# Casting half of layer two's feed-forward weights DRAM to DRAM, and convolving the sample by channel block

**Profiler page.** How to read it: one execution, slowest core, us unless ns; L and a number is a source line. 1 busy time by engine, 2 the same in 40 slices (tenths; PEclk the granted TensorE clock), 3 DMA queues, 4 the chain that set the end, 5 groups by cost and what they waited for, 6 DMA issues and landing times.

```text
span 1710.0 us, 28559 instructions; the slowest of 8 cores (1691.4 to 1710.0 us)
## 1 busy us (share of the span) xinstructions
PE 1505.8 (88%) x8680; PEld 831.0 (49%) x8680; DVE 984.0 (58%) x2066; ACT 634.8 (37%) x1169; POOL 172.9 (10%) x329
## 2 busy tenths in 40 slices
PE   3385999999999998889999969999999988868997
PEld 2253545454545554456565525555454444434554
DVE  2747756546575766756484734867485848262222
ACT  1123443414343434433435333343435343234234
POOL 2301111110000010000001111110002000000000
PEclk9676999999999999989999989999999999878999
DMA  9954499999955425883327999784334533325332
GB/s 177 189 105 179 123 214 223 233 248 205 197 175 192 165 99 167 262 266 127 130 87 185 228 219 231 171 285 168 129 137 147 198 136 108 123 91 195 126 112 86
DMA packets 99516, 292.21 MB, mean 171 GB/s; under 512 B 8614, under 2 KB 39338, under 8 KB 90538
## 3 DMA queue, kind: packets, MB, share of 16 engines
q1 hardware_dynamic: 49242, 191.55, 32.8%
q0 software_dynamic: 36048, 47.45, 20.1%
q10 hardware_dynamic: 14080, 51.39, 9.1%
HBM read 264.87 MB, written 79.76 MB: 202 GB/s over the span
## 4 chain that ended last, share of the span: by engine, by line
PE 65%; DMA 12%; DVE 9%; issue 8%; ACT 4%; POOL 1%; DVEq 0%; SPq 0%; another core or an unknown queue 0%; ACTq 0%; POOLq 0%
PE ps L602 23%; PE ps L587 19%; PE ps L472 8%; PE ps L555 7%; DMA W<-w_ff 5%; DVE acc L1012 4%; DMA Win<-w_in 2%; PE ps L492 2%; DMA x_d<-xF 2%; DVE xs L1050 1%; PE ps L564 1%; DMA W<-w2b 1%; DMA y<-xF 1%; PE ps L465 1%; PE ps L542 1%
## 5 line engine op out<-in xcount | busy, mean ns | idle before, releaser
L602 PE MATMUL ps<-W,ab 128*128 128x512 bf16 x2176 | 509.9, 387 | 24.8 <-DMA W<-w_ff 12.0
L1012 DVE SCALAR_TENSOR_TENSOR acc<-Greg,cA,acc 128x256 f32<-128x256 f32 (+1 forms) x1080 | 447.1, 468 | 3.1 <-DVE CX L936 2.4
L602 PEld LDWEIGHTS ps<-W,ab 128*128 128x128 bf16 x2176 | 212.7, 99 | 282.2 <-issue 55.6
L842 ACT ACTIVATE ab<-ps 128x512 bf16<-128x512 f32 (+1 forms) x320 | 170.3, 533 | 416.5 <-PE ps L587 369.2
L1078 DVE TENSOR_TENSOR xF<-ps,xF 128x512 f32<-128x512 f32 x272 | 185.5, 687 | 205.1 <-PE ps L602 204.7
L587 PE MATMUL ps<-h2B,W 128*128 128x320 bf16 (+1 forms) x1536 | 265.1, 329 | 9.1 <-ACT ab L842 9.1
L472 PE MATMUL ps<-hT,Win 128*128 128x256 bf16 (+1 forms) x2016 | 236.2, 275 | 37.5 <-DMA Win<-w_in 14.0
L587 PE MATMUL ps<-h2A,W 128*128 128x512 bf16 x1024 | 247.6, 394 | 8.7 <-DMA W<-w_ff 6.2
L472 PEld LDWEIGHTS ps<-hT,Win 128*128 128x128 bf16 x2016 | 194.0, 101 | 83.6 <-issue 45.4
L587 PEld LDWEIGHTS ps<-h2B,W 128*128 128x128 bf16 x1536 | 151.3, 99 | 107.4 <-issue 13.8
L830 ACT ACTIVATE ab<-ab 128x512 bf16<-128x512 bf16 (+1 forms) x320 | 176.3, 562 | 0.0
(11 more groups left out here) (127 smaller groups left out, 980.9 us busy)
## 6 DMA issues: line engine op xcount, KB each, us to landing
W<-w1b SPq DMA_DIRECT2D x48, 1024.0 KB, 5.6
W<-w2b SPq DMA_DIRECT2D x96, 512.0 KB, 5.7
x_d<-xB SPq DMA_DIRECT2D x34, 512.0 KB, 3.0
xF<-x_d ACTq DMA_DIRECT2D x34, 512.0 KB, 6.7
W<-w_ff POOLq DMA_DIRECT2D x16, 1024.0 KB, 21.8
W<-w_ff POOLq DMA_DIRECT2D x32, 512.0 KB, 20.0
w1b<-W SPq DMA_DIRECT2D x16, 1024.0 KB, 11.4
w2b<-W SPq DMA_DIRECT2D x32, 512.0 KB, 11.0
```

The costliest lines, as they stand in the source:

```text
L602: ins = h.matmul(ps[b][:], lhsT=ab[:, k, t * 128:(t + 1) * 128], rhs=w2slot(p, q, k)[:, hf * 512:(hf + 1) * 512], start=k == 0, stop=k == 7)
L842: h.activation(out=ab[:, j, o:o + n], in_=ps[unit_bank(key)][:, :n], func=AF.Relu).then_inc(*tick("a_rl", key))
L1012: ins = h.scalar_tensor_tensor(out=acc[:, c, :n], in0=gsrc(gg, c, k), scalar=bcw(l, k, c), in1=acc[:, c, :n], op0=ALU.mult, op1=ALU.add)
```

**Old kernel.**

| what | value |
|---|---|
| time, median of 3 runs | 1718.65 us (1714.06 to 1718.89) |
| the profiled execution's own time | 1711.62 us |
| its span, slowest core (4) | 1710.0 us (1691.4 to 1710.0 over the cores) |
| PE busy, share of the span | 1505.8 us, 88% |
| DVE busy | 984.0 us, 58% |
| DVE `acc` L1012 in the chain that ended last | 4% of the span |
| DMA `W<-w_ff` in the same chain | 5% of the span |
| layer one: sample's gated rows (`Greg` L919) start on DVE, then the first tap (L1008) | 690.10 and 690.77 us |
| layer one: TensorE's L542 for the sample starts | 715.84 us |

**Computes.**

```python
h = rmsnorm(x, norm1_g)
z = h @ w_in                                   # split into za_u, za_v, zb_a, zb_g, zc_b, zc_c, zc_x
v = layernorm(gelu(za_v), a_ln_g, a_ln_b)
ya = gelu(za_u) * spatial_fn(v, ws_tril, a_bias)
xb = concatenate([hist_b, zb_a * sigmoid(zb_g)])        # 30 rows of history, then the new ones
yb = silu(layernorm(causal_dwconv(xb, b_conv_w) + b_conv_b, b_ln_g, b_ln_b))   # 31 taps, 256 channels
xc = concatenate([hist_c, zc_c * zc_x])
yc = zc_b * causal_dwconv(xc, c_conv_w)                 # 3 taps
x = x + concatenate([ya, yb, yc]) @ w_out
x = x + square(relu(rmsnorm(x, norm2_g) @ w_ff1)) @ w_ff2     # 1024 -> 4096 -> 1024
...
```

**Patch.** For quarters 2 and 3 of piece 4 the float32 weights are no longer loaded into `W1` and `W2` and stored: GpSimd's queue writes them as bf16 from the inputs straight to `w1b` and `w2b`, in twelve transfers spread over a planned 260 us or so around pieces 2 and 3, and piece 4 then reloads them through SyncE's queue as later pieces do. The sample's history is fetched in two halves with a semaphore each, and VectorE goes through all 31 taps of one channel block before the other's.

```diff
-CAST = (0, 4)
+def cast(p, q):
+    return p == 0 or (p == 4 and q < 2)
...
             def long_conv():
-                for k in range(31):
-                    for c in range(2):
-                        yield due(gg, 0.155 + 0.5 * (2 * k + c) / 62)
...
+                order = [(k, c) for c in range(2) for k in range(31)] if samp else [(k, c) for k in range(31) for c in range(2)]
+                for no, (k, c) in enumerate(order):
+                    yield due(gg, 0.155 + 0.5 * no / 62)
+                    if k == 0:
+                        if samp:
+                            h.wait_ge(*at("d_gs%d" % c, l))
...
+                    else:
+                        h.wait_ge(*at("v_conv", (gg, k - 1, c)))
...
         def pool_cast(h):
...
+            for q in (2, 3):
+                for b in range(2):
+                    yield FT[2] - 30.0 + 70.0 * (2 * q - 4 + b)
+                    c0 = q * 1024 + b * 512
+                    h.dma_start(out=w1b[1, 2 * q + b].rearrange("p (k n) -> p k n", k=8),
+                                in_=w_ff1[1, :, c0:c0 + 512].rearrange("(k p) n -> p k n", p=128)).then_inc(*tick("d_cast", 1, 16))
+                    for i in (2 * b, 2 * b + 1):
+                        yield FT[2] - 5.0 + 70.0 * (2 * q - 4 + b) + 25.0 * (i % 2)
+                        r0 = q * 1024 + i * 256
+                        h.dma_start(out=w2b[1, 4 * q + i].rearrange("p (k n) -> p k n", k=2),
+                                    in_=w_ff2[1, r0:r0 + 256, :].rearrange("(k p) n -> p k n", p=128)).then_inc(*tick("d_cast", 0, 16))
...
         def sp_mixer(h, gg):
...
+                h.wait_ge(*at("v_conv", (gg - 2, 30, 1)))
+                h.wait_ge(*at("a_halo", gg - 1))
+                h.dma_start(out=GS[:, 0, 0:480], in_=gs_d[l][:, 0:480]).then_inc(*tick("d_gs0", l, 16))
                 yield due(gg - 1, 0.70)
                 h.wait_ge(*at("v_conv", (gg - 1, 30, 1)))
                 h.wait_ge(*at("e_st", (l, "gp")))
-                h.dma_start(out=GS[:, :, 0:480], in_=gs_d[l].rearrange("p (c t) -> p c t", c=2)).then_inc(*tick("d_gs", l, 16))
+                h.dma_start(out=GS[:, 1, 0:480], in_=gs_d[l][:, 480:960]).then_inc(*tick("d_gs1", l, 16))
...
         def sp_reload(h):
...
+                        if (p, q) == (4, 2):
+                            h.wait_ge(*at("d_cast", 0))
```

More of the change, by code:

```diff
@@ L526, in pe_mixer @@
                     yield due(gg, 0.5 + 0.02 * s)
+                    h.wait_ge(*at("d_gs0", l))
+                    h.wait_ge(*at("d_gs1", l))
                     h.wait_ge(*at("v_glu", gg))
@@ L583, in pe_ff @@
                                 h.wait_ge(*at("a_t2", (gg, i)))
-                        h.wait_ge(*at("d_%s1_%d" % ("w" if p in CAST else "v", j // 4), (p, q)))
+                        h.wait_ge(*at("d_%s1_%d" % ("w" if cast(p, q) else "v", j // 4), (p, q)))
                         claim(h, b, "a_rl", key)
@@ L600, in pe_ff @@
                                 u = (p * 4 + q) * 4 + k // 2
-                                h.wait_ge(*at("d_%s2_%d" % ("w" if p in CAST else "v", u % NW2), u))
+                                h.wait_ge(*at("d_%s2_%d" % ("w" if cast(p, q) else "v", u % NW2), u))
                             ins = h.matmul(ps[b][:], lhsT=ab[:, k, t * 128:(t + 1) * 128], rhs=w2slot(p, q, k)[:, hf * 512:(hf + 1) * 512],
@@ new lines, in long_conv @@
+                order = [(k, c) for c in range(2) for k in range(31)] if samp else [(k, c) for k in range(31) for c in range(2)]
[4 more added lines that the diff above has]
+                            h.wait_ge(*at("d_gs%d" % c, l))
+                        if c == 0:
+                            h.wait_ge(*at("v_glu", gg))
+                            if g > 0 and not samp:
+                                h.wait_ge(*at("a_halo", gg))
+                            if gg > 0:
+                                h.wait_ge(*at("a_th", gg - 1))
+                        ins = h.tensor_scalar(out=acc[:, c, :n], in0=gsrc(gg, c, 0), scalar1=bcw(l, 0, c), scalar2=bcb(l, c),
+                                              op0=ALU.mult, op1=ALU.add)
+                    else:
+                        h.wait_ge(*at("v_conv", (gg, k - 1, c)))
+                        ins = h.scalar_tensor_tensor(out=acc[:, c, :n], in0=gsrc(gg, c, k), scalar=bcw(l, k, c), in1=acc[:, c, :n],
+                                                     op0=ALU.mult, op1=ALU.add)
+                    ins.then_inc(*tick("v_conv", (gg, k, c)))
@@ L1130, in pool_weights @@
                             in_=w_out[0, hf * 512:(hf + 1) * 512, :].rearrange("(k p) n -> p k n", p=128)).then_inc(*tick("d_wout", 0, 16))
-            for p in CAST:
+            for p in (0, 4):
                 l = PIECES[p][0]
                 for q in range(4):
+                    if not cast(p, q):
+                        continue
                     for b in range(2):
@@ L1140, in pool_weights @@
                             h.wait_ge(*at("e_f1", key))
-                            if pp in CAST:
+                            if cast(pp, qq):
                                 h.wait_ge(*at("d_ws1_%d" % b, (pp, qq)))
@@ L1355, in sp_reload @@
             for p in range(1, NP):
-                if p in CAST:
-                    continue
                 l = PIECES[p][0]
                 for q in range(4):
+                    if cast(p, q):
+                        continue
                     for b in range(2):
@@ L1364, in sp_reload @@
                         h.wait_ge(*at("e_f1", key))
-                        if p - 1 in CAST and q == 0:
-                            h.wait_ge(*at("d_ws1_%d" % b, (p - 1, 3)))
+                        if cast(pp, qq):
+                            h.wait_ge(*at("d_ws1_%d" % b, (pp, qq)))
+                        if p - 4 * l == 1 and cast(4 * l, q):
+                            h.wait_ge(*at("d_ws1_%d" % b, (4 * l, q)))
+                        if (p, q) == (4, 2):
+                            h.wait_ge(*at("d_cast", 0))
                         h.dma_start(out=W1[b][:].rearrange("p k n -> p (k n)"), in_=w1b[l, 2 * q + b]).then_inc(
@@ L1375, in sp_reload @@
                         h.wait_ge(*at("e_f2", key))
-                        if p - 1 in CAST:
-                            w = ((p - 1) * 4 + q) * 4 + i
+                        if cast(pp, qq):
+                            h.wait_ge(*at("d_ws2_%d" % (v % NW2), v))
+                        if p - 4 * l == 1 and cast(4 * l, q):
+                            w = (4 * l * 4 + q) * 4 + i
                             h.wait_ge(*at("d_ws2_%d" % (w % NW2), w))
-                            if v < 16 * p:
-                                h.wait_ge(*at("d_ws2_%d" % (v % NW2), v))
                         h.dma_start(out=W2[u % NW2][:].rearrange("p k n -> p (k n)"), in_=w2b[l, 4 * q + i]).then_inc(
```

**Outcome.** The kernel now needs 1.6% more time.

| | before | after |
|---|---|---|
| time, median | 1718.77 us | 1745.43 us |
| ratio, undisturbed runs | | 1.0157 (95%: 1.0129 to 1.0184) |
| the profiled execution's own time | 1711.62 us | 1747.22 us |
| span of its slowest core | 1710.0 us (core 4) | 1745.7 us (core 5) |
| span, median of the 8 cores | 1706.5 us | 1734.0 us |

The kernel became 1.6% slower, by 27 us.

What follows compares the result with a forecast made beforehand. The prediction took the sample's convolution on VectorE and piece 4's float32 weight loads as the bounds where the change acts. 1718.65 + 10 + 5 - 4 + 1 gave about 1730 us, between 1716 and 1743 us.

Steps and rivals of the forecast that it cites:

- Taps of one block in a row start later: Sample's convolution on VectorE: taps need about 0.52 us each, 0.25 us more; about 40 of 62 count, 10 us per sample.
- Layer one plus 10 us: Layer one's sample: history already there when the gated rows were ready, so nothing is won against the slower taps; plus 10 us.
- Layer two plus 5 us: Layer two's sample: VectorE stood 17.8 us for the history; its first half comes 5 us earlier, leaving plus 5 us.
- Piece 4 minus 4 us: Piece 4's float32 weight waits: mainly in quarter 1, which still loads float32; quarters 2 and 3 waited little; 4 us won.
- The casts plus 1 us: Pieces 2 and 3: twelve casts burden the DMA engines; a similar cast left TensorE idle 9 us; spread out, 1 us.

**Why the prediction had the right direction and too small a size.**

The kernel went from 1718.77 to 1745.43 us, 27 us slower. The main cause is twofold: the sample's taps taken block by block, 16.9 us over the two layers (9.4 and 7.5 us in the stretches that hold them), and the last casts, 7.0 us, where they meet the loads and stores at the change from the sample to piece 3. The forecast was 1730 us with an upper bound of 1743 us.

- *Taps of one block in a row start later, each 0.25 us, about 40 of them for 10 us in each sample.* The mechanism held. From start to start a tap takes 0.45 to 0.46 us in place of 0.26, so 0.19 us more each (the forecast took a last-to-start gap of 0.17 us; the runs show about 0.1). But 48 taps follow one another directly, not 40, and 48 times 0.19 us is 9.1 us: two errors nearly cancel, so that the size came out close is in part luck. The taps of a sample took 34.3 to 34.5 us in place of 24.9 to 25.4. With the order and the halves of the history but no casts, the kernel's ratio to before was 1.0082 (1.0036 to 1.0129); with the order alone put back, sixteen taps took 4.28 us again.
- *Layer one plus 10 us.* It was 9.4 us. On core 4, where it was 10.0 us, TensorE's wait for the last tap went from 3.1 to 7.2 us, and waits for other steps of the same slowed VectorE make up most of the rest (3.3 us for the spatial part's `vb`, not waited for before, and 1.5 us more for the finished `cat`).
- *Layer two plus 5 us, because the first half of the history comes 5 us earlier.* This step failed. The wait for the history was 17.80 us before and 18.67 us after on the slowest cores; as a median over the cores, from the gated rows to the first tap, 18.5 and 17.4 us, and the other kernels with two halves lie between 17.3 and 19.6 us. Both halves are issued one behind the other, behind the same reloads, so splitting the fetch moved nothing. With block order and no casts the stretch was 9.8 us longer, so nothing was given back; in the change it was 7.5 us.
- *Piece 4 minus 4 us.* This failed too. From the next layer's first group to its eighth the change was 1.0 us shorter, but the kernels without casts were 1.7 and 2.5 us shorter, so nothing was won that can be told. Timed from the first matmul of a quarter to that of the next, quarters 2 and 3, whose weights were moved, did become shorter (medians over the cores: 45.2 to 44.7 us and 44.3 to 42.5 us). Quarter 1, whose weights still come as float32 and in which TensorE stood most, became longer: 59.0 to 62.1 us. It takes 60.8 to 62.1 us in all four kernels with casts and 58.2 to 59.4 us in the three without; why is open.
- *The casts plus 1 us, because they are spread out.* This is the term that was mis-sized most. It was 7.0 us in the change and 13.3 us with the casts alone. Spread as they were they cost pieces 1 and 2 nothing (planned closer together, 9.3 us); the cost is mostly where the last three are issued, among the stores of the state, the norm weights and the reloads at the start of piece 3. Put 90 us later, these three left 1.4 us there (median of the cores; three cores still lose over 5 us), and the kernel (with alternating taps) took as long as before, ratio 1.0002 (0.9977 to 1.0026).

How the casts work in the change itself is seen on core 4. ScalarE's waits for the stores of the running sum, from 690 to 840 us, before:

```profile
ACT ab L842 <- DMA x_d<-xF: 3.1, 1, 3.1
```

and after:

```profile
ACT ab L847 <- DMA x_d<-xF: 15.8, 2, 8.7
```

ScalarE issues the reload of the running sum in its own order and stands there until the store has landed, so the activations behind it come late, and TensorE waits for them. In the same stretch, before:

```profile
PE ps L587 <- ACT ab L842: 0.3, 1, 0.3
```

and after:

```profile
PE ps L592 <- ACT ab L847: 5.3, 3, 2.7
```

On the eight cores this wait is 1.7 to 6.7 us after and 0.3 us before; with the block order and no casts it is 0.3 us on seven cores and 0.9 on one. With the casts alone the larger wait was another, VectorE's for the norm weights: 7.0 to 20.9 us over the cores, at most 2.8 us before. Each core has its own mixture, and both are waits for transfers that land late in these 100 us. The Trainium skill says (DMA: Bandwidth & Descriptors, section "Queues, rings and completion order") that each DMA engine serves in turn the queues that have work, a packet at a time; the trace with the casts alone agrees in that both queues were served at once: from 744 to 762 us on core 1 the packets of GpSimd's queue took 25.1% of the engines' time and those of SyncE's 72.9%, and the norm weights landed 17.1 us after their issue. Without casts GpSimd's queue moved nothing from 727 to 734 us, and they landed after 6.2 us. No run here shows that the turns go packet by packet. Other transfers land late without a cast too: a load of the projection weights took 17.3 us on core 1 of the kernel before.

The two costs do not add up: 13.3 us of the casts alone became 7.0 us with the block order. The sample then ends 9.4 us later, so the loads behind it start further behind the cast that was issued at about 711 us (core 1). The traces fit this: on that core the cast lands at 732 us in the change, before the norm weights' load is issued at 739 us, and the load lands after 6.1 us; with the casts alone the same cast, issued at 718 us, lands at 747 us, behind the load's issue at 744 us, and the load takes 17.1 us. No run moved this alone. The 6.5 us of the stretch from the fourth to the fifth group stay open too. No cast runs there, and the cores of one kernel differ by 12.7 us in it; what varies is TensorE's wait for piece 0's float32 weights, 0 to 9.8 us over the cores before and 4.4 to 12.1 us after, at a lower granted clock where the wait is long (core 5: 0.98 before, 0.90 after).

**What to carry to other kernels.**

Before an order is changed so that a transfer may be waited for later, compare the start-to-start time of both orders, and look at what is queued ahead of the transfer: two independent chains woven together hid a gap here that one chain shows at every step. A background transfer costs what it meets, so keep it out of the stretch in which the next stage's first loads and stores run. And move the weights that are waited for: here the half that was moved was not that half. When a median over the cores says that a cost is gone, look at each core too.

**What was not expected of the hardware.**

- A tap of 128x128 float32 on VectorE lasts 0.35 us, and starts 0.26 us behind the one before it if it depends on the last but one, 0.45 to 0.46 us if it depends on that one (16 in 4.28 us and in 7.18 us). The Trainium skill (VectorE: DVE Perf Modes, section "The DRAIN you can't avoid") reports a chain of copies that took as long with a semaphore after each as with one at its end. No run here leaves the semaphores out, as every tap has one in both orders: what the order changes is which tap is waited for, and waiting for the one directly ahead costs 0.19 us each. Whether the wait or the dependence itself costs this is not separated.
- Issuing can itself take long on SyncE: three stores of the state took 9.76 us before and 17.84 us with the casts alone, by the rows of core 1. A cast beside them is not enough for that, as in the change the same three took 10.36 us on that core, with a cast issued at 710.95 us just ahead of them.
- Halving a 480 KB fetch did not bring its first half earlier: it took 13.6 us from issue to the first tap, the whole had taken 13.1 us (1487.64 to 1500.71).
